# Token rounding inside the key and value layer, and the first head's matrices assembled in the preparation stage

## The edit

The key and value layer's VectorE program gains four copies (rounded part) and four subtractions (rest) behind its last convolution step, and the stage `split` is left out. In the preparation stage the queue of SyncE fetches the first head's matrix, its two sets of inverses and its values between two weight tiles, and GpSimd assembles the six operands. In the scan all of this is left out for the first head, GpSimd writes only that head's diagonal blocks of `invt`, and the other transfers are renumbered. The first head's transposes use two banks that are free then; they come behind y5, and the scaling of its keys comes behind z6.

```diff
@@ -761,6 +762,12 @@
         dve.wait_ge(out["mod_out"], 1)
         dve.scalar_tensor_tensor(out=k.gain2[:], in0=k.mod_x[:, 64:80], scalar=1.0, in1=k.col("norm2_g"),
                                  op0=ALU.add, op1=ALU.mult).then_inc(out["mod_out"], 1)
+        dve.wait_ge(step, KT * WIDTH)
+        for q in range(0, KT, 4):
+            dve.tensor_copy(k.r(64 + q, 4), k.t(32 + q, 4)).then_inc(out["h_high"], 1)
+        for q in range(0, KT, 4):
+            dve.wait_ge(out["h_high"], q // 4 + 1)
+            dve.tensor_tensor(k.r(176 + q, 4), k.t(32 + q, 4), k.r(64 + q, 4), ALU.subtract).then_inc(out["h_low"], 1)
...
+def compact_inverse(dram, n, m):
+    first = 4 * m * P + (n // 8) * 2 * P + (n % 8) * 4
+    return bass.AP(dram.tensor, first * 1024, [[32, P], [32 * 1024, 8], [1, 32]])
+
+
+def from_diagonal(pool, dst, src, use, done):
+    for b in range(4):
+        at = slice(32 * b, 32 * b + 32)
+        ins = pool.tensor_copy(dst[at, :, at], src[at, use[b]])
+    ins.then_inc(done, 1)
+
+
+def off_diagonal5(pool, dst, mat, done):
+    for d, b, c in ((0, 0, 1), (1, 1, 0), (0, 2, 3), (1, 3, 2)):
+        rows, cols = slice(32 * b, 32 * b + 32), slice(32 * c, 32 * c + 32)
+        ins = pool.tensor_copy(dst[rows, :, cols], mat[rows, d, :, cols])
+    ins.then_inc(done, 1)
+
+
+def off_diagonal6(pool, dst, mat, done):
+    for b, d, cols in ((0, 0, slice(64, 128)), (1, 0, slice(64, 128)), (2, 1, slice(0, 64)), (3, 1, slice(0, 64))):
+        rows = slice(32 * b, 32 * b + 32)
+        ins = pool.tensor_copy(dst[rows, :, cols], mat[rows, d, :, cols])
+    ins.then_inc(done, 1)
+
...
+PLAIN, TURNED = (0, 1, 0, 1), (1, 0, 1, 0)
+PLAIN6, TURNED6 = (0, 0, 1, 1), (1, 1, 0, 0)
+FIRST_MAT, FIRST_PLAIN, FIRST_TURNED, FIRST_V = 164, 168, 169, 170
...
+                if j == 42:
+                    for b in range(2):
+                        sp.wait_ge(m_out[b], 16 * HEADS // 2)
+                    sp.wait_ge(attn_done, HEADS)
+                    sp.wait_ge(qg_done, HEADS)
+                    sp.wait_ge(k.inverse_out, 32 * 2)
+                    sp.dma_start(flat(k.t(FIRST_MAT, 4)), matrix_of(scratch["m"], 0)).then_inc(first_in, 16)
+                    for m, dst in enumerate((first_turned, first_plain)):
+                        sp.dma_start(dst.rearrange("p d c t -> p (d c) t"),
+                                     compact_inverse(scratch["inv"], 0, m)).then_inc(first_in, 16)
+                    sp.wait_ge(k.spilled, 96)
+                    sp.dma_start(flat(k.t(FIRST_V, 2)), scratch["v"][:, 0:2].rearrange("p s c -> p (s c)")).then_inc(
+                        k.first_v_in, 16)
...
+            pool.wait_ge(late_zeroed, 1)
+            pool.wait_ge(zeroed, 4)
+            pool.wait_ge(first_in, 48)
+            from_diagonal(pool, d5, first_plain, PLAIN, first_set)
+            off_diagonal5(pool, n5, first_mat, first_set)
+            from_diagonal(pool, r5, first_turned, TURNED, first_set)
+            off_diagonal6(pool, n6, first_mat, first_set)
+            from_diagonal(pool, d6, first_plain, PLAIN6, first_set)
+            from_diagonal(pool, r6, first_turned, TURNED6, first_set)
...
@@ -1676,6 +1743,8 @@
 
     def ahead(n, use):
 
+        if n == 0 and use in (T0, T1):
+            return bank(O[use - T0])
         return side(n - 1, use)
...
                 sp.dma_start(aq[n % 2], scratch["aq"][n]).then_inc(aq_in[n % 2], 16)
 
             sp.wait_ge(k.inverse_out, 32 * 2)
-            inverses_in(0)
-            matrix_in(0)
-            values_in(0)
-            attention_in(0)
             inverses_in(1)
             matrix_in(1)
+            attention_in(0)
             values_in(1)
...
+            pool.wait_ge(zeroed, 1)
+            for b in range(4):
+                ins = pool.tensor_copy(invt[0][quarter(b), :, :, quarter(b)], first_turned[quarter(b)])
+            ins.then_inc(invt_set, 1)
+            for n in range(1, HEADS):
+                pool.wait_ge(plain_in[n % 2], 16 * ((n + 1) // 2))
+                pool.wait_ge(x5_ready, n)
+                from_diagonal(pool, d5, plain[n % 2], PLAIN, d5_set)
+                pool.wait_ge(mat_in, 16 * n)
+                off_diagonal5(pool, n5, mat, n5_set)
+                pool.wait_ge(turned_in[n % 2], 16 * ((n + 1) // 2))
+                pool.wait_ge(y5_ready, n)
+                pool.wait_ge(z5_ready, n)
+                from_diagonal(pool, r5, turned[n % 2], TURNED, r5_set)
...
+                pool.wait_ge(x6_ready, n)
+                off_diagonal6(pool, n6, mat, n6_set)
+                from_diagonal(pool, d6, plain[n % 2], PLAIN6, d6_set)
+                pool.wait_ge(z6_ready, n)
+                from_diagonal(pool, r6, turned[n % 2], TURNED6, r6_set)
...
             def x6_(n):
-                pe.wait_ge(n6_set, n + 1)
-                pe.wait_ge(d6_set, n + 1)
+                if n >= 1:
+                    pe.wait_ge(n6_set, n)
+                if n >= 1:
+                    pe.wait_ge(d6_set, n)
                 pe.wait_ge(y5_kept, n + 1)
-                pe.wait_ge(ksc_done, 2 * (n + 1))
-                pe.wait_ge(kneg_done, 2 * (n + 1))
+                if n >= 1:
+                    pe.wait_ge(ksc_done, 2 * (n + 1))
+                    pe.wait_ge(kneg_done, 2 * (n + 1))
                 level(ahead(n, X6), n6, d6, x6_ready)
...
             def w_(h):
                 pe.wait_ge(x6_kept, h + 1)
+                if h == 0:
+                    pe.wait_ge(ksc_done, 2)
+                    pe.wait_ge(kneg_done, 2)
...
             def new(h, s):
                 if s == 0:
                     pe.wait_ge(invt_set, h + 1)
+                    pe.wait_ge(vtok_done, h + 1)
                     for d in range(2):
                         pe.wait_ge(z6_kept[d], h + 1)
...
             x5_(0)
+            y5_(0)
             turn(0)
-            y5_(0)
             z5_(0)
             x6_(0)
...
             x5_out(0)
-            values(0)
             z5_out(0)
             x6_out(0)
+            values(0)
             z6_out(0)
...
             for b in range(2):
                 dve.memset(invt[b].rearrange("p d c t -> p (d c t)"), 0.0).then_inc(zeroed, 1)
-            scaled(0, ksc[0], k.kdec, ksc_done)
-            scaled(0, kneg, k.negegc, kneg_done)
             y5_out(0)
             z5_out(0)
             z6_out(0)
+            scaled(0, kneg, k.negegc, kneg_done)
+            scaled(0, ksc[0], k.kdec, ksc_done)
...
         linear(k, "kv", w_in[32:64], 32, k.hx, 2 * L, "scalar",
                lambda act, j, ps: act.copy(k.t(80, 64)[:, bass.ds(j * 2, 2), :].rearrange("p s c -> p (s c)"), ps),
                side=grid_conv_side(k), following3=w_in[64:66])
-        split(k, "split_q", 32, 64, 176)
         query_stage(k, w_in[64:80], rounded(64), rounded(176), i["w_conv_out"])
```

More of the change, by code:

```diff
@@ L84, in __init__ @@
         self.keys_in = sem("peer_keys_in")
+        self.first_v_in = sem("first_values_in")
         self.act_out = [sem(f"expert_acts_out{b}") for b in range(2)]
@@ L680, in sems @@
         out["mod_in"] = [k.sem(stage, f"mod_rows_in{r}") for r in range(2)]
-        for n in ("mod_step", "mod_summed", "mod_out"):
+        for n in ("mod_step", "mod_summed", "mod_out", "h_high", "h_low"):
             out[n] = k.sem(stage, f"later_{n}")
@@ L1337, in delta_prepare @@
     four = lambda b: k.ps[b][:].rearrange("p (c t) -> p c t", t=P)
+    n5, n6, d5, r5, d6, r6 = (flat(k.t(144 + 2 * m, 2)).rearrange("p (c t) -> p c t", t=P) for m in range(6))
+    first_mat = flat(k.t(FIRST_MAT, 4)).rearrange("p (d c t) -> p d c t", d=2, t=P)
+    first_plain, first_turned = (k.t(slot, 1).rearrange("p s (d c t) -> p (s d) c t", d=2, t=32)
+                                 for slot in (FIRST_PLAIN, FIRST_TURNED))
     key = lambda h: flat(k.t(80 + 2 * h, 2)).rearrange("p (c t) -> p c t", t=P)
@@ L1355, in delta_prepare @@
         sub_step, sub_done, late_zeroed = sem("sub_step"), sem("sub_done"), sem("late_zeroed")
+        first_in, first_set = sem("first_head_in"), sem("first_head_set")
         block = stage.enter_context(nc.Block())
@@ L1658, in delta_scan @@
     n5, n6, d5, r5, d6, r6, x5, x6 = (four(at(144 + 2 * m, 2)) for m in range(8))
+    first_turned = k.t(FIRST_TURNED, 1).rearrange("p s (d c t) -> p (s d) c t", d=2, t=32)
+    first_v = four(at(FIRST_V, 2))
     vtok = [four(at(176 + 2 * b, 2)) for b in range(2)]
@@ L1706, in matrix_in @@
             def matrix_in(n):
-                if n >= 1:
-                    sp.wait_ge(n5_set, n)
-                    sp.wait_ge(n6_set, n)
+                if n >= 2:
+                    sp.wait_ge(n5_set, n - 1)
+                    sp.wait_ge(n6_set, n - 1)
                 sp.dma_start(mat.rearrange("p d c t -> p (d c t)"), matrix_of(scratch["m"], n)).then_inc(mat_in, 16)
             def inverses_in(n):
-                if n >= 2:
-                    sp.wait_ge(d6_set, n - 1)
-                    sp.wait_ge(r6_set, n - 1)
+                if n >= 3:
```

(46 more changed lines are left out.)

## What the kernel has to compute

```python
def gated_delta_chunked(q, k, v, g, beta, s0):
    ...
    m = jnp.where(strict, jnp.einsum('nbhik,nbhjk->nbhij', kb, kc) * decay, 0.0)
    t_inv = lax.linalg.triangular_solve(m + eye, jnp.broadcast_to(eye, m.shape), left_side=True,
                                        lower=True, unit_diagonal=True)
    u = jnp.einsum('nbhij,nbhjv->nbhiv', t_inv, vc * bc[..., None])
    w = jnp.einsum('nbhij,nbhjk->nbhik', t_inv, kb * jnp.exp(gcum)[..., None])
    attn = jnp.einsum('nbhik,nbhjk->nbhij', qc, kc) * decay

    def step(S, inp):
        q_i, k_i, u_i, w_i, g_i, a_i = inp
        v_new = u_i - jnp.einsum('bhck,bhkv->bhcv', w_i, S)
        o = (jnp.einsum('bhck,bhkv->bhcv', q_i * jnp.exp(g_i)[..., None], S)
             + jnp.einsum('bhij,bhjv->bhiv', a_i, v_new))
        ...
```

## Where the time went without the edit

| | |
|---|---|
| median of 3 runs | 4474.61 us |
| the profiled execution | 4470.73 us |
| its span | 4468.8 us |
| TensorE busy | 4289.4 us, 96% |
| VectorE, ScalarE, GpSimd busy | 2837.7, 1827.8, 208.6 us |
| mean granted clock of TensorE | 0.978 |

### Profiler output for the unedited kernel

How to read it: one execution, slowest core, us unless ns; L and a number is a source line. 1 busy time by engine, 2 the same in 40 slices (tenths; PEclk the granted TensorE clock), 3 DMA queues, 4 the chain that set the end, 5 groups by cost and what they waited for, 6 DMA issues and landing times. The chain is left out here.

```text
span 4468.8 us, 74720 instructions
## 1 busy us (share of the span) xinstructions
PE 4289.4 (96%) x28624; PEld 3773.7 (84%) x28624; DVE 2837.7 (63%) x4808; ACT 1827.8 (41%) x2687; POOL 208.6 (5%) x530
## 2 busy tenths in 40 slices
PE   8999999997998999999999999999999899999999
PEld 1984444876997899999999999788888799999999
DVE  5559774764687665447776665555555557765746
ACT  1520000441764333444445555344444455444534
POOL 0000000000001650000000000000000000200000
PEclk9999999988999999999999999999999899999999
DMA  9456553325876424456655555566666354444454
GB/s 360 164 200 259 220 220 145 136 88 221 298 260 189 127 88 170 161 188 196 208 194 180 177 178 185 210 218 214 215 218 212 131 197 174 142 161 151 170 190 160
DMA packets 211450, 846.43 MB, mean 189 GB/s; under 512 B 67520, under 2 KB 105760, under 8 KB 122144
## 3 DMA queue, kind: packets, MB, share of 16 engines
q1 hardware_dynamic: 211232, 843.37, 54.0%
HBM read 792.85 MB, written 50.45 MB: 189 GB/s over the span
## 5 line engine op out<-in xcount | busy, mean ns | idle before, releaser
L2429 PE MATMUL bank<-rounded,rounded 128*128 128x256 f32 x2048 | 590.8, 288 | 2.7 <-DVE rounded L2554 2.7
L2431 PE MATMUL bank<-rounded,rounded 128*128 128x256 f32 x2048 | 579.9, 283 | 0.0
L2430 PE MATMUL bank<-rounded,rounded 128*128 128x256 f32 x2048 | 579.7, 283 | 0.0
L3184 PE MATMUL bank<-rounded,rounded 128*128 128x256 f32 x1856 | 533.8, 288 | 9.7 <-DVE rounded L3431 6.1
L3186 PE MATMUL bank<-rounded,rounded 128*128 128x256 f32 x1856 | 526.0, 283 | 0.0
L3185 PE MATMUL bank<-rounded,rounded 128*128 128x256 f32 x1856 | 526.0, 283 | 0.0
L283 DVE TENSOR_TENSOR rounded<-arena,rounded 128x1024 fp32r<-128x1024 f32 x256 | 313.4, 1225 | 305.6 <-ACT rounded L276 305.5
L198 PE MATMUL bank<-arena 128*128 128x512 f32 x1024 | 446.4, 598 | 2.3 <-PEq L98 2.3
L3431 DVE TENSOR_TENSOR rounded<-arena,rounded 128x1024 fp32r<-128x1024 f32 x232 | 292.3, 1260 | 240.8 <-ACT rounded L3231 240.2
L2482 ACT ACTIVATE rounded<-arena 128x1024 fp32r<-128x1024 f32 x256 | 270.9, 1059 | 422.5 <-PE bank L2431 421.7
L276 ACT ACTIVATE rounded<-arena 128x1024 fp32r<-128x1024 f32 x256 | 271.3, 1060 | 393.9 <-PE bank L2767 388.2
(11 more groups left out here) (478 smaller groups left out, 9785.1 us busy)
## 6 DMA issues: line engine op xcount, KB each, us to landing
arena<-in_w_in SPq DMA_DIRECT2D x244, 1024.0 KB, 4.8
arena<-in_peer_u SPq DMA_DIRECT2D x128, 1024.0 KB, 5.0
arena<-in_peer_v SPq DMA_DIRECT2D x128, 1024.0 KB, 4.8
arena<-in_w_mod SPq DMA_DIRECT2D x96, 1024.0 KB, 6.7
arena<-in_w_out SPq DMA_DIRECT2D x40, 1024.0 KB, 4.8
arena<-in_w_conv_out SPq DMA_DIRECT2D x16, 1024.0 KB, 4.9
arena<-in_w_dn_out SPq DMA_DIRECT2D x16, 1024.0 KB, 4.8
arena<-in_peer_w_q SPq DMA_DIRECT2D x16, 1024.0 KB, 5.6
```

The source lines that it names most:

```text
L2429: pe.matmul(out, wh, hi(kt), start=(kt == 0), stop=False)
L2430: pe.matmul(out, wh, lo(kt), start=False, stop=False)
L2431: mm = pe.matmul(out, wl, hi(kt), start=False, stop=(kt == KT - 1))
L3184: pe.matmul(out, wh, hi(kt), start=(kt == 0), stop=False)
```

## Forecast, written ahead of the run

TensorE was taken to set the pace of the whole kernel and to stand still at both changed places. Savings of 6.5 + 0.6 + 11.3 - 0.4 = 18.0 us gave 4456.6 us, range 4452.0 to 4463.0.

## Measured

The edit hardly moved the run time (-0.21%).

The kernel after takes 4467.16 us (median of 15 runs, 4459.07 to 4473.65), the kernel before beside it 4475.70 us. The ratio is 0.9979, with a 95% interval of 0.9971 to 0.9987. So the change gives about 9 us, where 18 were forecast.

What follows compares the result with a forecast made beforehand.

Steps and rivals of the forecast that it cites:

- the sum's largest term: Scan start: with the first head's matrices assembled beforehand, the w products start near 1434.0 instead of 1445.32, saving 11.3 us.
- The rounding fits into VectorE's idle time, and a pause of 6.5 us goes: Key and value layer's end: copies and subtractions, about 10 us, run beside matmuls; dropping the stage before queries saves 6.5 us.
- 0.6 us more because TensorE would start faster: Query layer's start: a shorter gap might avoid the half-clock start seen after the old gap; called open, counted as 0.6 us.
- The first product of the scan runs 1.4 us behind the preparation's last: Scan start: with matrices assembled beforehand, the first product can run near 1425.1 instead of 1434.10.
- The rounds of products and copies take 6.3 us: First head in the scan: four rounds estimated at 6.3 us, against an old stretch of 10.7 us with GpSimd waits.
- The four scalings behind the rounds: First head in the scan: four scalings now follow the rounds and take 2.5 us before the w products.
- The rest of the scan follows: Later heads should follow the earlier start, since GpSimd's copies for the second head start about 10 us earlier too.
- 0.4 us for the preparation's additions, by a late weight tile: Preparation stage: four more transfers queue ahead of a weight tile and GpSimd copies there; 0.4 us charged for lateness.
- The strongest way to the other side, small packets that delay weight tiles: Preparation transfers delay several weight tiles, second head's matrices come late; over 18 us given back, 4477 us; no separate chance.

Runs made afterwards that it cites:

- the second: The kernel after, unchanged, measured again beside the same runs of the kernel before: 4466.68 us, ratio 0.9978 (0.9969 to 0.9987).
- The rounding alone: Kernel before with only VectorE's token rounding moved into the key and value layer and its stage removed: 4473.14 us against 4475.79, ratio 0.9987.
- the first head's part alone: Kernel after with the rounding stage put back, first head still fetched and assembled in the preparation: 4470.11 us against 4475.79, ratio 0.9983.

## Looking back

### Why the prediction was wrong

The direction was right, the size was not: 18.0 us were forecast (4456.6 us, range 4452.0 to 4463.0), and about 9 came (4467.2 us). The gain comes from two shortened pauses of TensorE, 6.4 us between the key and value layer and the query layer and 9.1 us ahead of the scan's first product (from 10.4 to 1.3 us). The step that failed is the sum's largest term: 11.3 us were forecast for the scan, and 7.8 came. The first head's chain behind the second pause was taken for 1.5 us shorter than it is, its last products ran at the lower clock (1.4 us), and a wait that the change adds was not priced (0.6 us). The preparation's additions cost 1.4 us more than forecast, and a gain of 0.6 us from a sooner full clock did not come. These steps make 5.5 of the missing 9 us; the rest is at the end of this section.

- **The rounding fits into VectorE's idle time, and a pause of 6.5 us goes: right.** The copies and subtractions end some 20 us ahead of the layer's end, and the pause fell from 10.3 to 3.9 us in all five profiles that have this part. The copies take 0.6 us each, not 1.2, which doesn't matter there.
- **0.6 us more because TensorE would start faster: wrong.** The lower clock is granted for 2.8 to 6.2 us behind the pause of 3.9 us (five profiles) and for 3.7 to 5.9 us behind that of 10.3 (four). The query products take 111.6 to 113.0 us with the shorter pause and 111.9 to 112.9 without.
- **The first product of the scan runs 1.4 us behind the preparation's last: right,** 1.3 us.
- **The rounds of products and copies take 6.3 us: too little.** They take 7.95 us to the first scaling. Three times TensorE stands for 0.7 us until a product is copied, 2.0 us in all. The estimate was worked out from no row, so what of the 1.65 us it left out can't be told; these hand-overs are the likely part. The first head's w products, the first that need every scaled key, started 9.8 us earlier and not 11.3. The four scalings behind the rounds took the forecast 2.5 us, and they set that start: with the w products made to wait for two of the four alone, they started 1.15 us sooner.
- **The rest of the scan follows: not quite.** The w products of the first head took 2.90 us in place of 1.50: TensorE, which had worked in short bursts with waits of 0.7 to 1.8 us between them, was granted half its clock there. The lower clock came among these products in three of the five profiles with the change's scan and not in the other two, so it is in part bad luck. And the wait for the copied values, which the change gives to every head, costs 0.04 us in each of the last nine, 0.2 us in one of them, and 0.6 us over the scan; with that wait kept for the first head alone these heads were back from 14.80 to 14.75 us. The forecast did not price this line of the diff.
- **0.4 us for the preparation's additions, by a late weight tile: the wrong cost and the wrong cause.** They cost 1.8 us, the same in all six profiles that have the copies: one stretch of 96 weight products takes 14.43 to 14.46 us in place of 12.68. With the four transfers alone the same stretch took 12.68 us. It is GpSimd's copies, which stretch VectorE's small steps by a fifth (284 to 342 ns) in a stage in which VectorE releases TensorE. The forecast named the copies and charged only for a late tile. The preparation as a whole took 5.0 us longer in the first pair of profiles; the other 3.3 us are chance as far as the profiles go, since it takes 318.2 to 324.6 us with the copies and 319.4 to 322.3 without.
- **The strongest way to the other side, small packets that delay weight tiles, did not come:** the transfers alone left the kernel at 4475.25 us, the one of before beside it at 4475.53.

By these rows the change is worth 6.4 + 7.8 - 1.8 = 12.4 us. The medians give 8.5 us in the first measurement and 9.1 in the second, whose interval of 5.8 to 13.9 us holds the 12.4. The rounding alone gave 2.7 us by the medians and the first head's part alone 5.7. Between 12.4 and about 9 lie 3 to 4 us. Two waits outside the changed stages account for 0.9 of them: TensorE's pause behind the scan is 0.3 us longer in all four profiles with both parts, and the end of the program behind TensorE's last product 0.6 us longer in all five in which VectorE rounds the tokens. What makes them longer is not shown.

The remaining 2 to 3 us stay open. The largest difference left is in the products of a stage 1.1 ms behind the scan, `expert_output`: 726.3 to 730.9 us in the six profiles with GpSimd's copies, 724.2 to 725.8 in the three without, and the lower clock is granted there for 23 to 25 us and for 18 to 19. Whether this belongs to the change or to chance is not settled: with the transfers and copies alone the kernel was at most 1.8 us slower by its interval. The convolution stage, which seemed to lose 5 us in the first pair of profiles, did not: over nine profiles it takes 195.7 us with the shorter pause and 196.2 us without.

### What to carry to other kernels

When a chain of dependent products loses its first wait, price each hand-over that is left from a row, here 0.7 us of TensorE's waiting for each copy that stands alone, and don't count the rest of the chain at the pace of a busy stretch. Before work is moved to GpSimd "for free", look at which engine releases the bottleneck there: if it is VectorE with two operands in SBUF, GpSimd's copies take time from it. Where the time of one kernel moves by 0.3% with the granted clock, compare the same stretch in several profiles, not two spans, and do so for the stages behind the change as well.

### What the runs showed of the hardware

GpSimd and VectorE slow each other. In the preparation stage a VectorE step on 30 elements of two SBUF operands took 0.28 us in place of 0.19, and one of GpSimd's copies took up to 1.35 us where the median is 0.29. The view of GpSimd's copies of one line in that stretch of the kernel after (minimum, median, maximum in ns):

```profile
L1332 POOL COPY arena<-arena x16: 283/294/1347, 1384.7 to 1396.8; 32x128 f32<-32x128 f32 x16
```

The four longest, 1.19 to 1.35 us, fall together with VectorE's subtraction of 1.2 us. The Trainium skill, in "SBUF — State Buffer", section "Who interferes with whom", says that a VectorE instruction with two SBUF inputs contends with a GpSimd instruction that reads SBUF. The trace agrees: with GpSimd still, the same stretch took 12.68 us, and with its copies 14.43.

The lower clock can come without a long pause. TensorE fell to 0.50 in the scan's start of the kernel after, where its waits were 0.7 to 1.8 us long, and stayed at 1.00 through the same products in the kernel with the head part alone.
